# Splitting the V rows that are summed beside PE by columns over VectorE, ScalarE and GpSimd

## The edit

In blocks 0 and 3, 115 turns instead of 91 are summed beside PE (53 and 62 are listed, 41 and 50 before). VectorE adds only the first 640 columns of such a V row. ScalarE scales the last 384 columns in place with the weight, where it made a diagonal for PE's turns, and GpSimd adds them to `dve_sum`: the addition of turn n - 9 stands in GpSimd's order just before the gather of turn n. A gather into the slot of such a turn waits for both additions. The three lists of PLACES are replaced as a whole; their numbers are left out below.

```diff
--- before
+++ after
@@ the turns of the rows between the steps of the schedule @@
 PLACES = {
     "pe": (
...
     "act": (
...
     "dve": (
...
 }
@@ which rows are summed beside PE @@
 SUMMED_BY_DVE = {
-    0: (5, 7, 17, 19, 20, 22, 26, 28, 31, 32, 34, 37, 41, 43, 44, 47, 49, 54, 61, 63, 70, 71, 72, 73, 74, 75, 76, 77,
-       78, 79, 80, 81, 87, 89, 90, 91, 92, 93, 95, 97, 127),
-    3: (2, 4, 5, 6, 7, 8, 9, 10, 11, 14, 16, 18, 19, 20, 21, 23, 25, 28, 29, 32, 36, 37, 40, 41, 43, 44, 46, 48, 57, 58,
-       59, 63, 66, 67, 68, 69, 70, 71, 73, 80, 83, 84, 85, 86, 87, 88, 89, 104, 105, 127),
+    0: (5, 7, 17, 19, 20, 22, 26, 28, 31, 32, 34, 37, 41, 43, 44, 47, 49, 52, 54, 56, 60, 61, 63, 64, 68, 70, 71, 72,
+       73, 74, 75, 76, 77, 78, 79, 80, 81, 84, 87, 88, 89, 90, 91, 92, 93, 94, 95, 97, 98, 102, 106, 110, 127),
+    3: (2, 4, 5, 6, 7, 8, 9, 10, 11, 14, 16, 18, 19, 20, 21, 23, 25, 28, 29, 30, 32, 34, 36, 37, 38, 40, 41, 42, 43,
+       44, 46, 48, 50, 54, 57, 58, 59, 62, 63, 66, 67, 68, 69, 70, 71, 73, 74, 78, 80, 83, 84, 85, 86, 87, 88,
+       89, 90, 94, 98, 104, 105, 127),
 }
 SHARED_WITH_DVE = tuple(SUMMED_BY_DVE)
+
+OF_DVE = 640
+ADDED_BEFORE = 1
 
 
 def summed_by_dve(n):
@@ @@
         half_summed = sem("half_summed")
         row_used = sem("row_used")
         row_added = sem("row_added")
+        rest_scaled = sem("rest_scaled")
+        rest_added = sem("rest_added")
         gelu_ready = sem("gelu_ready")
         weight_ready = sem("weight_ready")
         diag_ready = sem("diag_ready")
@@ @@
 
         @block.gpsimd
         def _(pool):
+            def add_rest(n):
+
+                slot, before = n % RING, summed_before(n)[1]
+                row, into = uv_rows[:, slot, 1, OF_DVE:D], dve_sum[:, OF_DVE:D]
+                pool.wait_ge(rest_scaled, before + 1)
+                if before:
+                    pool.wait_ge(rest_added, before)
+                if before == summed_before(n - n % PER_TOKEN)[1]:
+                    if before:
+                        pool.wait_ge(acc_drained, n // PER_TOKEN)
+                    nc.gpsimd.tensor_scalar(into, row, 1.0, None, ALU.mult).then_inc(rest_added, 1)
+                else:
+                    nc.gpsimd.tensor_tensor(into, row, into, ALU.add).then_inc(rest_added, 1)
+
             for q in range(6):
                 for k in range(PER_TOKEN):
                     n = q * PER_TOKEN + k
@@ @@
                     part, first_head, _ = part_of(q, k // TOPK)
                     if k == first_head * TOPK:
                         pool.wait_ge(experts_ready, PICK[(q, part)])
+                    if n >= RING - ADDED_BEFORE and summed_by_dve(n - RING + ADDED_BEFORE):
+                        add_rest(n - RING + ADDED_BEFORE)
                     if n < RING:
                         pool.wait_ge(w_used, last_early(WSLOTS + slot))
                     else:
                         by_pe, by_dve = summed_before(n - RING + 1)
                         if summed_by_dve(n - RING):
                             pool.wait_ge(row_added, by_dve)
+                            pool.wait_ge(rest_added, by_dve)
                         else:
                             pool.wait_ge(row_used, by_pe)
                     pool.indirect_dma_start(
@@ @@
                                              scale=gates[:, q % 3, at:at + 1]).then_inc(weight_ready, 1)
                     for j in range(G):
                         if summed_by_dve(first + j):
+                            rest = uv_rows[:, slot + j, 1, OF_DVE:D]
+                            act.wait_ge(weight_ready, first + j + 1)
+                            nc.scalar.activation(rest, rest, ACT.Copy, scale=weight[:, slot + j:slot + j + 1]).then_inc(rest_scaled, 1)
                             continue
                         act.wait_ge(weight_ready, first + j + 1)
                         before = summed_before(first + j)[0]
@@ @@
                         dve.wait_ge(row_used, summed_before(PER_TOKEN * (q + 1))[0])
                         if q in SHARED_WITH_DVE:
                             dve.wait_ge(row_added, summed_before(PER_TOKEN * (q + 1))[1])
+                            dve.wait_ge(rest_added, summed_before(PER_TOKEN * (q + 1))[1])
                             nc.vector.tensor_tensor(zz, acc[:, :, :], dve_sum[:, :].rearrange("p (a n) -> p a n", a=2),
                                                     ALU.add).then_inc(acc_drained, 1)
                             dve.wait_ge(acc_drained, q + 1)
@@ @@
                 if before:
                     dve.wait_ge(row_added, before)
                 if before == summed_before(n - n % PER_TOKEN)[1]:
-                    nc.vector.tensor_scalar(dve_sum[:, :], uv_rows[:, slot, 1, :], weight[:, slot:slot + 1], None,
+                    nc.vector.tensor_scalar(dve_sum[:, 0:OF_DVE], uv_rows[:, slot, 1, 0:OF_DVE], weight[:, slot:slot + 1], None,
                                             ALU.mult).then_inc(row_added, 1)
                 else:
-                    nc.vector.scalar_tensor_tensor(out=dve_sum[:, :], in0=uv_rows[:, slot, 1, :],
-                                                   scalar=weight[:, slot:slot + 1], in1=dve_sum[:, :],
+                    nc.vector.scalar_tensor_tensor(out=dve_sum[:, 0:OF_DVE], in0=uv_rows[:, slot, 1, 0:OF_DVE],
+                                                   scalar=weight[:, slot:slot + 1], in1=dve_sum[:, 0:OF_DVE],
                                                    op0=ALU.mult, op1=ALU.add).then_inc(row_added, 1)
 
             def expert_dots(first, until):
```

More of the change, by code:

```diff
@@ L374 @@
         "0 0 0 0 0 0 0 0 0 0 0 0 0 0 0 0 0 0 0 0 0 0 0 0 0 0 0 0 0 0 0 0 0 0 0 0 0 0 0 0 0 0 0 0 0 0 0 0 0 0 0 0 0 0 0 0 "
[10 rows of a table removed]
[10 rows of a table added]
+    ),
     "act": (
         "0 0 0 0 0 0 0 0 0 0 0 0 0 0 0 0 0 0 0 0 0 0 0 0 0 0 0 0 0 0 0 0 0 0 0 0 0 0 0 0 0 0 0 0 0 0 0 0 0 0 0 0 0 0 0 0 "
[10 rows of a table removed]
[10 rows of a table added]
+    ),
     "dve": (
         "0 0 0 0 0 0 0 0 0 0 0 0 0 0 0 0 0 0 0 0 0 0 0 0 0 0 0 0 0 0 0 0 0 0 0 0 0 0 0 0 0 0 0 0 0 0 0 0 0 0 0 0 0 0 0 0 "
[10 rows of a table removed]
[10 rows of a table added]
+    ),
 }
```

## The computation

```python
def one(args):
    x_blk, e_blk, g_blk = args          # 128 tokens, 128 experts each
    a = jnp.einsum('tkd,td->tk', u_tab[e_blk], x_blk).astype(jnp.float32)
    w = (g_blk * jax.nn.gelu(a, approximate=False)).astype(x_blk.dtype)
    return jnp.einsum('tk,tkd->td', w, v_tab[e_blk])
```

## Baseline

| | |
|---|---|
| median of three runs | 2333.28 us (2330.43 to 2334.29) |
| span of the profiled execution | 2331.6 us |
| PE busy | 1963.9 us (84%) |
| VectorE (DVE) busy | 1611.9 us (69%) |
| ScalarE (ACT) busy | 873.0 us (37%) |
| GpSimd (POOL) busy | 875.5 us (38%) |
| moved by DMA | 952.57 MB, mean 409 GB/s |
| mean granted clock of TensorE | 0.961 |

### Its profile

How to read it: one execution, slowest core, us unless ns; L and a number is a source line. 1 busy time by engine, 2 the same in 40 slices (tenths; PEclk the granted TensorE clock), 3 DMA queues, 4 the chain that set the end, 5 groups by cost and what they waited for, 6 DMA issues and landing times.

```text
span 2331.6 us, 22694 instructions
## 1 busy us (share of the span) xinstructions
PE 1963.9 (84%) x7014; PEld 1078.5 (46%) x7014; DVE 1611.9 (69%) x3515; ACT 873.0 (37%) x2609; POOL 875.5 (38%) x772
## 2 busy tenths in 40 slices
PE   7989999899889877799887889999887777777776
PEld 5677656564335322345533555666433232323222
DVE  0159988899894554654995778789989854644545
ACT  2344575433333322543333447443333322322222
POOL 0021455323423343343244435434354444343341
PEclk8999999898989999999999999999999999999999
DMA  9989999999999999999999999999999999999996
GB/s 396 420 324 392 403 421 420 420 367 415 415 421 421 422 422 422 421 421 419 419 413 421 421 374 421 421 419 414 384 402 422 421 421 422 422 422 421 422 422 280
DMA packets 138457, 952.57 MB, mean 409 GB/s; under 512 B 15576, under 2 KB 21848, under 8 KB 23904
## 3 DMA queue, kind: packets, MB, share of 16 engines
q0 software_dynamic: 110592, 805.36, 83.5%
q1 hardware_dynamic: 23168, 139.64, 14.6%
q10 hardware_dynamic: 4576, 6.12, 0.8%
HBM read 948.70 MB, written 2.36 MB: 408 GB/s over the span
## 4 chain that ended last, share of the span: by engine, by line
DMA 42%; PE 26%; DVE 23%; issue 4%; ACT 3%; POOL 1%; SPq 0%; DVEq 0%; ACTq 0%; POOLq 0%
DMA uv_rows<-in_peer_uv,experts 40%; PE acc L902 13%; DVE uv_rows L1558 9%; PE pair L943 5%; PE pair L953 3%; DVE dve_sum L1544 1%; POOL uv_rows L798 1%; DMA wtiles<-in_w_mod 1%; DVE arena L1472 1%; DMA wtiles<-in_w_in 1%; ACT diag L1155 1%; DVE picked L1511 1%; DVE top_i L1469 1%; PE pair L851 1%; PE pair L819 1%
## 5 line engine op out<-in xcount | busy, mean ns | idle before, releaser
L902 PE MATMUL acc<-uv_rows,diag 128*128 128x512 f32 x2708 | 1280.5, 620 | 269.1 <-ACT diag L1155 261.3
L798 POOL DMA_INDIRECT uv_rows<-in_peer_uv,experts x768 | 875.3, 1140 | 1425.7 <-PE acc L902 1122.4
L1558 DVE CUSTOM_DVE_ANT_0 uv_rows<-uv_rows,h_tok 128x1024 f32<-128x1024 f32 x768 | 934.3, 1225 | 545.4 <-DMA uv_rows<-in_peer_uv,experts 537.6
L902 PEld LDWEIGHTS acc<-uv_rows,diag 128*128 128x128 f32 x2708 | 510.3, 197 | 981.1 <-issue 533.3
L1142 ACT ACTIVATE gelu<-dots 128x2 f32<-128x2 f32 x384 | 78.3, 204 | 1110.4 <-DVE dots L1558 1109.7
L1155 ACT ACTIVATE diag<-consts,weight 128x128 f32<-128x128 f32 x677 | 232.0, 386 | 6.2 <-PE acc L902 5.6
L943 PE MATMUL pair<-wtiles,hT 128*128 128x256 f32 x880 | 194.7, 382 | 9.5 <-ACT hT L1103 5.5
L1146 ACT ACTIVATE weight<-gelu,gates 128x1 f32<-128x1 f32 x768 | 184.2, 287 | 12.6
L943 PEld LDWEIGHTS pair<-wtiles,hT 128*128 128x128 f32 x880 | 168.0, 191 | 40.7 <-issue 10.7
L953 PE MATMUL pair<-hT,wtiles 128*128 128x256 f32 (+1 forms) x896 | 160.7, 338 | 0.0
L953 PEld LDWEIGHTS pair<-hT,wtiles 128*128 128x128 f32 x896 | 142.9, 195 | 17.5 <-issue 5.3
(11 more groups left out here) (134 smaller groups left out, 1299.2 us busy)
## 6 DMA issues: line engine op xcount, KB each, us to landing
wtiles<-in_w_mod SPq DMA_DIRECT2D x28, 1024.0 KB, 10.5
wtiles<-in_peer_wq SPq DMA_DIRECT2D x28, 1024.0 KB, 10.2
wtiles<-in_w_in SPq DMA_DIRECT2D x21, 1024.0 KB, 9.3
uv_rows<-in_w_mod SPq DMA_DIRECT2D x20, 1024.0 KB, 15.3
uv_rows<-in_peer_uv,experts POOLq DMA_INDIRECT x768, 17.8
wtiles<-in_w_out SPq DMA_DIRECT2D x12, 1024.0 KB, 9.7
uv_rows<-in_w_in SPq DMA_DIRECT2D x7, 1024.0 KB, 28.6
uv_rows<-in_w_out SPq DMA_DIRECT2D x4, 1024.0 KB, 10.9
```

The source lines that it names most:

```text
L798: pool.indirect_dma_start(out=uv_rows[:, slot, :, :].rearrange("p t d -> p (t d)"), out_offset=None, in_=i["peer_uv"], in_offset=bass.Indi ...
L902: return nc.tensor.matmul(acc[:, half, :], diag[:, summed_before(n)[0] % DIAGS, :], uv_rows[:, n % RING, 1, half * 512:(half + 1) * 512], ...
L1558: nc.vector.tensor_tensor_reduce(out=uv_rows[:, slot, 0, :], in0=uv_rows[:, slot, 0, :], in1=h_tok[:, q % 3, :], scale=1.0, scalar=0.0, op ...
```

## Expected

The prediction took the kernel to be bound by its DMA transfers, at 421 or 422 GB/s in most slices. Half of 32 us lost in slower slices would return: 2333 less 16 is 2317 us, between 2300 and 2340.

## On the chip

The edit cost 1.4% of the run time.

The changed kernel takes 2366.0 us (2361.7 to 2368.5, four runs) against 2333.8 (2330.4 to 2335.1) for the kernel before beside it: a ratio of 1.0141, 95% interval 1.0128 to 1.0154. It is 32 us slower; 2317 was forecast.

The account below looks back on a forecast made before the run.

Parts of the forecast that it names:

- half of the lost transfers: Blocks 0 and 3: with PE and VectorE nearly full there, relieving them was expected to return half of 32 us.
- not 45: PE: 24 rows taken away at 1.9 us each were to save 45 us in all.
- the 161.0 of 379 us from 1311 to 1690: GpSimd from 1311 to 1690: waits 161.0 us for PE's sums, issuing no new gather because slots are not free.
- The 32 us of lost transfers: Slices from the fourth to the thirtieth: transfer time lost against 422 GB/s, 32 us in all.
- GpSimd's additions have room: GpSimd: additions estimated at 0.5 us each at VectorE's pace, with room, but in line before its gathers.
- the way to the other side: GpSimd awaits ScalarE's scaling before gathers, shortening the ring; a fifth of a microsecond lost per row, 2356 us; slower 0.24.
- VectorE pays 0.8 us for 640 columns: VectorE's additions: 115 rows at 0.8 us cost 92 us where 91 cost 117, so 25 us less.
- mostly blocks 0 and 3 that move: Slices with recoverable lost transfers were said to be those of blocks 0 and 3.
- ScalarE's price: ScalarE's scalings of 384 columns: estimated 0.6 us each, adding 60 us net of 24 diagonals, with room for it.

## Afterwards

### Why the prediction was wrong

**The outcome in one line.** The change costs 32 us mainly because the turns stand at new places and because GpSimd has work to do ahead of its gathers; the rows taken from PE win nothing that would pay for either. The parts, each a step from one kernel to the next, in one order: 24 more rows taken from PE and added whole on VectorE, +4.1 us (2336.9, against 2332.8 for the kernel before beside it); the new places of the turns, +17.7 (2354.6); VectorE's addition narrowed to 640 columns with the rest left out, -10.7 (2343.9); a microsecond of writes on GpSimd ahead of 113 of the gathers with ScalarE's scalings, +16.5 (2360.4); real additions in place of the writes, +5.6 (2366.0, intervals overlapping). In another order the sizes shift: after the 24 rows (2336.9) the whole split by columns costs 16.8 us with the old places (2353.7) and the new places then 12.3 (2366.0), while the split on the 91 rows alone costs 4.8.

**PE and VectorE are nearly full in blocks 0 and 3, so freeing them wins back half of the lost transfers, 16 us.** This is the step that failed. The half was not worked out from anything, and the sum held two parts of the change at nothing: the new places of the turns, which measured +18 us, and GpSimd's additions ahead of its gathers, +16.5. VectorE was not freed either: it was busy 47 us more in the changed kernel, 1659.1 us instead of 1611.9.

The rows alone win nothing. With the 24 rows moved to VectorE whole and nothing else changed, the kernel took 2336.9 us, 4 more than before. The two blocks before, then with the rows moved (stretch, its length; busy PE, PEld, VectorE, ScalarE, GpSimd; clock, DMA share, GB/s):

```profile
184.90:577.40 392.50, 364.24 (x1453) 241.52 (x1455) 352.49 (x801) 190.90 (x470) 154.16 (x124) 0.95 0.99 405
1311.00:1688.00 377.00, 345.70 (x1358) 227.83 (x1356) 324.24 (x654) 176.26 (x444) 158.62 (x126) 0.96 0.99 407
```

```profile
179.10:577.00 397.90, 351.05 (x1407) 238.43 (x1409) 366.19 (x814) 188.75 (x458) 161.97 (x124) 0.93 0.99 403
1310.00:1688.80 378.80, 335.88 (x1310) 226.12 (x1308) 337.63 (x666) 173.51 (x431) 166.67 (x126) 0.91 0.98 403
```

PE's busy time fell by 23 us, not 45: it stood idle for 90 us instead of 60, its granted clock went from 0.95 and 0.96 to 0.93 and 0.91, and each row left to it took 1.97 us of its time instead of 1.90. VectorE's rose by 27, and two thirds of the wait that GpSimd no longer spent on PE came back as a wait for VectorE. By the view of waits on GpSimd over the whole span, before and then with the 24 rows moved (the gathers are L798 and L805, PE's sums L902 and L909, VectorE's additions L1544 and L1551):

```profile
POOL uv_rows L798 <- PE acc L902: 1122.4, 558, 30.0
...
POOL uv_rows L798 <- DVE dve_sum L1544: 98.9, 40, 10.0
```

```profile
POOL uv_rows L805 <- PE acc L909: 1052.0, 522, 31.7
POOL uv_rows L805 <- DVE dve_sum L1551: 146.3, 57, 10.2
```

70 us less on PE, 47 more on VectorE. That GpSimd waited for PE did not say that PE was what made transfers late. It waited for PE where nothing was lost, too: from 1749 to 2273 us the kernel before moved 422 GB/s, and GpSimd waited 295.5 of these 524 us for PE, a larger share than the 161.0 of 379 us from 1311 to 1690 on which the prediction rested. So the wait by itself does not show lost transfers. PE and VectorE work down the same chain of turns and mixer steps, busy 709.9 and 676.7 of 769.5 us, and relieving one by loading the other moves the wait.

Whether freeing both engines with the old places would win something is not shown, because no run does just that. The nearest has the new places and the rest of the columns left out: PE was busy 34 us less and VectorE 21 us less in the two blocks than before, and it took 2343.9 us, 11 more than before.

The 32 us of lost transfers, half of which were to come back, were added up from fortieths of the span, and the sum was a little off, without weight for the outcome: the slices below 421 GB/s from the fourth to the thirtieth come to 35 us, and the one at 402 lies behind block 3's last sum at 1688 us.

**The turns laid anew were given no price; they cost 18 us.** Two kernels with the same 115 whole rows differ in nothing but the places. Here is a stretch of block 3 in which both do 432 matmuls and 45 instructions on GpSimd (columns as above), first with the old places, then with the new:

```profile
1399.00:1516.00 117.00, 103.27 (x432) 68.61 (x432) 104.53 (x162) 68.08 (x158) 63.13 (x45) 0.85 1.01 421
```

```profile
1412.00:1530.00 118.00, 95.62 (x432) 65.63 (x431) 102.94 (x161) 69.69 (x163) 63.95 (x45) 0.91 0.99 399
```

421 GB/s against 399, with nearly the same work. The longest waits of GpSimd in it are 4.2 and 13.3 us. Where the 13.3 come from stands in VectorE's timeline with the new places (start, duration, line, work, idle before it in brackets), and the line of GpSimd's that follows:

```profile
1496.24 1.22 DVE L1565 CUSTOM_DVE_ANT_0 uv_rows<-uv_rows,h_tok 128x1024 f32<-128x1024 f32 x1 [0.44 <-DMA uv_rows<-in_peer_uv,experts]
...
1499.85 0.29 DVE L1334 TENSOR_TENSOR arena<-pair,inv_sum 128x128 f32<-128x128 f32 x1 [2.30 <-PE pair L858]
1505.64 1.23 DVE L1539 TENSOR_TENSOR arena<-consts,mod_cols 128x1024 f32<-128x1024 f32 x1 [5.49 <-PE pair L826]
1506.78 2.67 DVE L1551 SCALAR_TENSOR_TENSOR dve_sum<-uv_rows,weight,dve_sum 128x1024 f32<-128x1024 f32 x2
```

```profile
1508.33 1.93 POOL L805 DMA_INDIRECT uv_rows<-in_peer_uv,experts  x1 [13.29 <-DVE dve_sum L1551]
```

VectorE has done the dots that its list gives it before two mixer steps, and then stands 2.30 and 5.49 us waiting for PE. Two rows are ready to be added, with their weights done on ScalarE by 1498.2, but their additions stand behind those steps, and the gather into the freed slot waits 13.29 us. With the old places the same steps come like this:

```profile
1486.99 0.29 DVE L1334 TENSOR_TENSOR arena<-pair,inv_sum 128x128 f32<-128x128 f32 x1
1487.31 1.22 DVE L1565 CUSTOM_DVE_ANT_0 uv_rows<-uv_rows,h_tok 128x1024 f32<-128x1024 f32 x1
...
1491.06 1.22 DVE L1539 TENSOR_TENSOR arena<-consts,mod_cols 128x1024 f32<-128x1024 f32 x1 [0.98 <-PE pair L826]
```

Dots lie between the two steps, and the wait for PE is 0.98 us. This one place makes the longest wait of a gather 9 us longer and does not account for all 18 us of the places; the others were not traced one by one.

**GpSimd's additions have room, but stand in line before its gathers: named as the way to the other side, 2356 us, and left out of the sum.** This is the second cause. Its price was put on ScalarE's scaling coming late; that wait is 31 us in all, and the scalings alone come to 6 us (2350.1 against 2343.9, intervals touching). The line itself costs more: with 34 one-column writes, 1.05 us, ahead of 113 of the gathers and 113 scalings left out, the kernel took 2358.6 us against 2343.9 without the writes. GpSimd in the changed kernel, in a run of summed rows:

```profile
1526.32 1.01 POOL L804 TENSOR_TENSOR dve_sum<-uv_rows,dve_sum 128x384 f32<-128x384 f32 x1
1527.49 1.37 POOL L824 DMA_INDIRECT uv_rows<-in_peer_uv,experts  x1 [0.16 <-POOL dve_sum L804]
1528.88 1.14 POOL L804 TENSOR_TENSOR dve_sum<-uv_rows,dve_sum 128x384 f32<-128x384 f32 x1
1530.16 1.77 POOL L824 DMA_INDIRECT uv_rows<-in_peer_uv,experts  x1
1531.95 1.01 POOL L804 TENSOR_TENSOR dve_sum<-uv_rows,dve_sum 128x384 f32<-128x384 f32 x1
1533.12 1.37 POOL L824 DMA_INDIRECT uv_rows<-in_peer_uv,experts  x1 [0.16 <-POOL dve_sum L804]
```

GpSimd has no gap above 0.2 us here and issues two gathers in 5.63 us (1527.49 to 1533.12). Two turns are 2 x 1,048,576 bytes, 4.97 us at 422 GB/s. An engine that is busy 43% of the span is slower than the transfers in this run of rows, and the share over the span hid it. It does not take VectorE's stalls (below) for that; with the writes alone, in such a run:

```profile
1514.03 1.73 POOL L834 DMA_INDIRECT uv_rows<-in_peer_uv,experts  x1 [0.15 <-POOL spent L813]
1515.76 1.05 POOL L813 MEMSET spent<- 128x1 f32 x34
1517.23 1.47 POOL L834 DMA_INDIRECT uv_rows<-in_peer_uv,experts  x1 [0.43 <-DVE dve_sum L1586]
...
1528.38 0.94 POOL L834 DMA_INDIRECT uv_rows<-in_peer_uv,experts  x1 [0.42 <-POOL spent L813]
```

Five gathers take 14.35 us (1514.03 to 1528.38), 2.87 us each against 2.48 for the transfer of one. In both runs of rows the transfers themselves still moved 415 and 418 GB/s, from gathers issued earlier; how the lag turns into 15 us of lost transfers further on was not traced.

**VectorE pays 0.8 us for 640 columns, 25 us less in all: mis-sized, in sign too.** Alone the addition takes 884 ns, with GpSimd adding beside it 1089 on average, so that 113 of them took 123.1 us where 89 whole ones had taken 114.2; the dots went from 1225 to 1262 ns. The dots before:

```profile
L1558 DVE CUSTOM_DVE_ANT_0 uv_rows<-uv_rows,h_tok 128x1024 f32<-128x1024 f32 x768 | 934.3, 1225 | 545.4 <-DMA uv_rows<-in_peer_uv,experts 537.6
```

VectorE in the same run of the changed kernel, two turns:

```profile
1527.95 1.21 DVE L1588 CUSTOM_DVE_ANT_0 uv_rows<-uv_rows,h_tok 128x1024 f32<-128x1024 f32 x1
...
1529.09 2.01 DVE L1588 CUSTOM_DVE_ANT_0 uv_rows<-uv_rows,h_tok 128x1024 f32<-128x1024 f32 x1
...
1531.03 2.62 DVE L1574 SCALAR_TENSOR_TENSOR dve_sum<-uv_rows,weight,dve_sum 128x640 f32<-128x640 f32 x2
```

A dot that meets an addition of GpSimd's (1528.88) takes 2.01 instead of 1.22 us; the pair of additions, 1.77 alone, takes 2.62. Two turns come to 5.63 us (the next dot starts at 1533.58), the same as GpSimd's. With the 115 rows added whole at the old places, two such turns are:

```profile
1498.21 2.67 DVE L1551 SCALAR_TENSOR_TENSOR dve_sum<-uv_rows,weight,dve_sum 128x1024 f32<-128x1024 f32 x2
1500.80 1.22 DVE L1565 CUSTOM_DVE_ANT_0 uv_rows<-uv_rows,h_tok 128x1024 f32<-128x1024 f32 x1
...
1501.94 1.22 DVE L1565 CUSTOM_DVE_ANT_0 uv_rows<-uv_rows,h_tok 128x1024 f32<-128x1024 f32 x1
...
1503.09 2.67 DVE L1551 SCALAR_TENSOR_TENSOR dve_sum<-uv_rows,weight,dve_sum 128x1024 f32<-128x1024 f32 x2
```

4.88 us (1498.21 to 1503.09), just under the transfer's 4.97: the narrower addition bought nothing there and lost its own gain to the stalls. With GpSimd only writing (the scalings kept), the dots and additions are back, by the page of that kernel:

```profile
L1592 DVE CUSTOM_DVE_ANT_0 uv_rows<-uv_rows,h_tok 128x1024 f32<-128x1024 f32 x768 | 927.2, 1224 | 530.3 <-DMA uv_rows<-in_peer_uv,experts 525.7
...
L1578 DVE SCALAR_TENSOR_TENSOR dve_sum<-uv_rows,weight,dve_sum 128x640 f32<-128x640 f32 x113 | 100.0, 885 | 18.2 <-ACT weight L1176 14.5
```

The Trainium skill's page "SBUF — State Buffer", section "Who interferes with whom", says that a VectorE instruction with two SBUF inputs contends with a GpSimd instruction that reads SBUF and not with one that only writes it. Both halves agree with these rows: 1262 and 1089 ns beside the reading additions, 1224 and 885 beside the writes.

The stalls took 61 us of VectorE's busy time (1598.0 with writes, 1659.1 with additions) and at most a few us of the time (2360.4 against 2366.0, intervals overlapping). That VectorE has room to stand still while GpSimd holds up the gathers would fit this; no run isolates it.

**What held.** The sum was right that it is mostly blocks 0 and 3 that move (28 of the 35 us between the two traced executions are in them; the stretch between the blocks took 733.6 us before and 735.4 after), and in ScalarE's price, 600 ns.

**What stays open.** How the 18 us of the new places spread over single places. How the 15 us of GpSimd's line divide between the microsecond of writes and the wait for the weight in front of it, which was 24 us over nine waits. Why the split costs 5 us on 91 rows and 17 on 115 with the same places; longer runs of neighbouring summed rows, in which GpSimd's line is slower than the transfers, would fit, but no run isolates them. And what freeing both PE and VectorE alone would win.

### What to carry to other kernels

An engine that issues the gathers has to issue them, on average, as fast as they are transferred; work put on it is priced by the turn (here 2.8 us where the transfer takes 2.48), not by its busy share. A wait that names one engine in a ring of slots doesn't say that relieving this engine pays; look whether the same wait stands where the transfers run at their full rate, and take the work away alone, or move it without any other change, before building a schedule on it. A schedule laid anew is a change of its own and needs a run of its own with the same work.

### What the runs showed that was not expected

GpSimd's addition of 384 float32 columns takes 1.0 us at the least (992 ns), more than VectorE's of 640 columns alone (884 ns). Taking 24 rows from PE and changing nothing else lowered PE's mean granted clock in the two blocks from 0.95 and 0.96 to 0.93 and 0.91 of its full 2.4 GHz, and its busy time there by 23 us where the rows at their mean had taken 45. With 61 us of added stalls on an engine that is busy about nine tenths of a stretch, hardly 6 us of the span can be put down to them.
